# A decoder step's gate projection split between the front stage and a sample stage that moves up, with its pages in a ring of ten groups

## The chip, the cores and the metric

The kernel runs on one core of a Trainium2 chip. The metric is the device time of one execution in microseconds. The profiled execution gives a span, from the first to the last instruction, and all the rows below.

## The reference

One layer of a hybrid causal decoder in float32. It takes 1024 prompt rows and 64 sample rows (8 sequences of 8 new tokens, each with 4096 past positions). Cut to what matters:

```
h = rmsnorm(x) ; z = h @ w_in                       # 1088 x 1024 times 1024 x 5120
qa, ka, va, qb, kb, vb, g = split(z)                # 3072 columns of rows, 2048 of gates
gate = sigmoid(g + b_gate)
o_a = dilated windows (128,1), (512,4), (2048,16), mixed by their softmax sums
o_b = stick-breaking attention over all earlier positions; sample rows read a paged pool
x = x + (gate[0] * (o_a @ w_proj_a) + gate[1] * (o_b @ w_proj_b)) @ w_o
y = rmsnorm(x + conv_ffn(rmsnorm(x)))
```

Outputs are y, the new key and value rows, and the shifted caches (each cache row moves up by 8). The gates are used only at the very end, after both attentions.

## The kernel before, in words

The program runs five stages, each a block of five engines' instruction lists with a barrier behind it: `front_stage`, `prompt_dilated_stage`, `prompt_stick_stage`, `sample_stage`, `tail_stage`. In a list the order is written out by hand, and engines meet only in semaphores.

**Products.** Large products are made of three passes (high x high, high x low, low x high) of fp32r halves; ScalarE makes the high half (`head`), VectorE the rest (`rest`).

**Front stage.** It normalises nine row tiles, transposes them into `hT_hi` and `hT_lo`, and computes six chunks of 512 columns of z for all tiles (`project`, two weight buffers `raw`). Then come 16 blocks of 128 gate columns, each for all 1088 rows (`transposed_product`, 24 weights x 3 matmuls of 364, 364 and 360 columns), sigmoid on ScalarE, stored to `gs` in DRAM. GpSimd loads the weights and copies one 4 MB cache per chunk from the third chunk on.

**Prompt stages.** The dilated stage computes scores, softmax and values of three groups; its log sums go to DRAM and come back in another order (`ls`, `every`). The stick stage does the prompt's stick-breaking. Meanwhile it loads the first two steps' pages and copies the smaller caches.

**Sample stage.** 24 steps, three per sequence: two stick steps (16 pages of 256 KB each) and one dilated step (three pieces of 1 MB and one of 256 KB). A step's data come in four groups g, groups 0 and 1 issued by SP, 2 and 3 by GpSimd (`load_pages`, a loop of four single pages with a register load each). `SLOTS = 4` steps fit, and the load of step k waits for `v_done >= k - 3`, that is, for `values(k - 4)`. TensorE's list of one iteration k is

```
                if k + 1 < STEPS:
                    turn(k + 1)
                if is_stick(k):
                    carry(k)
                else:
                    turn_maxima(k)
                turn_weights(k)
                if k + 1 < STEPS:
                    scores(k + 1)
                if not is_stick(k):
                    spread_tops(k)
                values(k)
```

`turn(k + 1)` transposes the keys in eight parts e (group e//2, head pair e%2) through two PSUM banks; ScalarE copies the even parts out, VectorE the odd ones. `turn_weights` transposes the attention weights, which ScalarE and VectorE have made from the scores. `values(k)` reads the same pages again, so a group's memory is free only behind it; it increments `v_done`. Before the first step, `new_rows` and `new_sums` prepare the 64 new rows.

**Tail stage.** It reads gates and attention outputs back and does projections and the feed-forward part.

The functions that the change touches, with the profile's line numbers:

## Time and profile before

| what | us |
|---|---|
| median of two runs | 2072.36 (2069.66 and 2075.06) |
| span of the profiled execution | 2072.7 |
| front stage, projections | 0 to 317 |
| front stage, gates | 317 to 515 |
| dilated stage | 515 to 642 |
| stick stage | 642 to 782 |
| sample stage | 782 to 1086 |
| tail stage | 1086 to 2072.7 |

The profile gives no time for its execution besides the span. TensorE is busy 1904.4 us (92%), VectorE 995.9 (48%), ScalarE 591.6 (29%), GpSimd 116.1 (6%). A busy share is to be read within a stage, since the stages run one after the other. A granted clock of 1.00 is TensorE's upper level (2.4 GHz), 0.50 the lower one (1.2 GHz).

### The profile page before, as it was taken

The numbers are of one execution on the slowest core, as the hardware profiler recorded it, in microseconds if no ns is written. First come the engines' busy times: TensorE is split into PE (matmuls) and PEld (weight loads), VectorE is DVE, ScalarE is ACT, GpSimd is POOL, SyncE is SP. The second block draws the span as 40 slices with busy tenths as digits, with TensorE's granted clock in tenths as the row PEclk, the third lists the DMA queues.
The fourth block names the chain that finished last, engine by engine and source line by source line (L and its number), as shares of the span: only waits on it lengthen the run. The fifth ranks groups of instructions, "written<-read, shape, count | busy, mean of one in ns | idle before, by whom it ended". The sixth has DMA issues, their size and how long they took to land. (4 is left out here: it accounts for less than half of the span.)

```text
span 2072.7 us, 31712 instructions
## 1 busy us (share of the span) xinstructions
PE 1904.4 (92%) x11702; PEld 1612.2 (78%) x11702; DVE 995.9 (48%) x1976; ACT 591.6 (29%) x982; POOL 116.1 (6%) x210
## 2 busy tenths in 40 slices
PE   7999999998787767888877999999999999999996
PEld 6777779998455444565647889999999999999995
DVE  5213441000573854555548455465555546555547
ACT  4221001111854752333323133221231122123113
POOL 0000000000001101232200001000000000000000
PEclk9999999999787877999988999999999999999998
DMA  5444449311715706999945514221021022102102
GB/s 214 170 165 165 170 170 343 125 54 52 174 14 179 254 1 237 341 344 349 335 181 191 189 37 132 62 61 34 26 61 40 21 60 61 37 23 61 41 11 105
DMA packets 134911, 274.09 MB, mean 132 GB/s; under 512 B 23625, under 2 KB 76506, under 8 KB 130778
## 3 DMA queue, kind: packets, MB, share of 16 engines
q1 hardware_dynamic: 113434, 154.33, 22.5%
q0 software_dynamic: 21376, 118.38, 16.1%
q8 instruction: 68, 1.11, 0.2%
q14 instruction: 33, 0.27, 0.0%
HBM read 243.24 MB, written 78.97 MB: 155 GB/s over the span
## 5 line engine op out<-in xcount | busy, mean ns | idle before, releaser
L2032 DVE TENSOR_TENSOR tl_x<-tl_x,tl_ps 128x512 f32<-128x512 f32 (+1 forms) x198 | 135.0, 686 | 195.6 <-PE tl_ps L2247 192.7
L499 PE MATMUL tl_ps<-tl_T_lo,tl_up_hi 128*128 128x364 f32 (+1 forms) x1008 | 222.3, 329 | 0.0
L499 PE MATMUL tl_ps<-tl_T_hi,tl_up_lo 128*128 128x364 f32 (+1 forms) x1008 | 222.3, 329 | 0.0
L499 PE MATMUL tl_ps<-tl_T_hi,tl_up_hi 128*128 128x364 f32 (+1 forms) x1008 | 222.2, 329 | 0.0
L499 PEld LDWEIGHTS tl_ps<-tl_T_hi,tl_up_hi 128*128 128x128 f32 x1008 | 174.9, 188 | 1.4
L499 PEld LDWEIGHTS tl_ps<-tl_T_hi,tl_up_lo 128*128 128x128 f32 x1008 | 174.8, 188 | 0.0
L499 PEld LDWEIGHTS tl_ps<-tl_T_lo,tl_up_hi 128*128 128x128 f32 x1008 | 174.7, 188 | 0.0
L469 PE MATMUL fr_ps<-fr_w_hi,h_hi 128*128 128x512 f32 x384 | 153.9, 401 | 2.6 <-DVE h_lo L365 2.6
L469 PE MATMUL fr_ps<-fr_w_lo,h_hi 128*128 128x512 f32 x384 | 152.5, 397 | 0.0
L469 PE MATMUL fr_ps<-fr_w_hi,h_lo 128*128 128x512 f32 x384 | 152.4, 397 | 0.0
L2247 PE MATMUL tl_ps<-tl_dn_lo,tl_f_hi 128*128 128x512 f32 x360 | 140.3, 390 | 0.0
L2247 PE MATMUL tl_ps<-tl_dn_hi,tl_f_hi 128*128 128x512 f32 x360 | 140.2, 390 | 0.0
L2247 PE MATMUL tl_ps<-tl_dn_hi,tl_f_lo 128*128 128x512 f32 x360 | 140.2, 389 | 0.0
L376 DVE TENSOR_TENSOR fr_w_lo<-fr_raw,fr_w_hi 128x4096 fp32r<-128x4096 f32 x9 | 39.8, 4424 | 172.2 <-ACT fr_w_hi L280 172.1
L1822 ACT ACTIVATE tl_c<-tl_ps,tl_cb,tl_cw 128x728 f32<-128x728 f32 x43 | 41.3, 960 | 248.4 <-PE tl_ps L499 240.8
L1835 ACT ACTIVATE tl_f_hi<-tl_c 128x1088 fp32r<-128x1088 f32 x21 | 23.4, 1115 | 294.2 <-DVE tl_c L2022 294.2
L1215 DVE COPY pg_kt<-sm_tbank 128x512 f32<-128x512 f32 x96 | 63.1, 657 | 63.9 <-PE sm_tbank L1480 63.4
L469 PEld LDWEIGHTS fr_ps<-fr_w_hi,h_hi 128*128 128x128 f32 x384 | 72.7, 189 | 21.9 <-DVE h_lo L365 3.0
L703 DVE CUSTOM_DVE_ANT_0 pd_pr<-pd_sbank,pd_mask 128x128 f32<-128x128 f32 (+1 forms) x96 | 29.9, 349 | 122.9 <-PE pd_sbank L795 122.3
L469 PEld LDWEIGHTS fr_ps<-fr_w_hi,h_lo 128*128 128x128 f32 x384 | 72.6, 189 | 17.6
L499 PE MATMUL fr_ps<-h_hi,fr_w_lo 128*128 128x364 f32 (+1 forms) x384 | 86.2, 332 | 0.0
L469 PEld LDWEIGHTS fr_ps<-fr_w_lo,h_hi 128*128 128x128 f32 x384 | 72.6, 189 | 16.9
(300 smaller groups left out, 3428.7 us busy)
## 6 DMA issues: line engine op xcount, KB each, us to landing
out_s<-in_cache POOLq DMA_DIRECT2D x8, 4080.0 KB, 20.4
all_lead<-in_w_up SPq DMA_DIRECT2D x44, 512.0 KB, 4.6
fr_raw<-in_w_in POOLq DMA_DIRECT2D x9, 2048.0 KB, 8.8
pg_pages<-in_pool SPq DMA_DIRECT2D x64, 256.0 KB, 4.4
pg_pages<-in_pool POOLq DMA_DIRECT2D x64, 256.0 KB, 4.6
sm_pages<-in_pool POOLq DMA_DIRECT2D x64, 256.0 KB, 4.8
sm_pages<-in_pool SPq DMA_DIRECT2D x64, 256.0 KB, 4.7
zs<-fr_zt SPq DMA_DIRECT2D x48, 256.0 KB, 2.0
```

The source lines that it names most:

```text
L376: dve.tensor_tensor(w_lo[:, p % 2, :, :], raw[:, p % 2, :, :], w_hi[:, p % 2, :, :].bitcast(F32), ALU.subtract).then_inc(lo_done, 1)
L469: last = pe.matmul(zbank[t % 3], h[:, k, t * P:t * P + P], w[:, p % 2, k, :], start=(m == 0), stop=(m == 3 * KD - 1))
L499: last = pe.matmul(out[:, n * 512:n * 512 + b - a], lhs, rhs[:, a:b], start=(i == 0), stop=(i == len(pairs) - 1))
L703: dve.tensor_tensor_reduce(out=pr[:, hp, at[u] + h * wide:at[u] + h * wide + wide], in0=sbank[:, bank:bank + wide], in1=mask[:, m0:m0 + wi ...
L1215: eng.tensor_copy(dst, src).then_inc(moved[1], 1)
L1822: act.activation(pieces(c[:, k, 0:FRONT]), front(u), ACT.Identity, bias=cb[:, ds(j + k * FT, 1)], scale=cw[:, 2, ds(j + k * FT, 1)]).then_ ...
L1835: act.activation(f_hi[:, u, :], c[:, 1, :], ACT.Copy).then_inc(f_hi_done, 1)
L2032: dve.tensor_tensor(x, x, banks[m % len(banks)][0:n, :], ALU.add).then_inc(added, 1)
L2247: last = pe.matmul(dps[0:n, k * 512:k * 512 + 512], x, w[:, k * 512:k * 512 + 512], start=(q == 0), stop=(q == 5))
```

## The change

- The order of the stages becomes front, sample, dilated, stick, tail. The attention outputs of the new rows stay in SBUF (`o_new`).
- The gates are split by rows. The front stage computes rows 640 to 1087 (448 columns per matmul, `hB`), the other 640 rows (`hA`) stay in SBUF as fp32r halves for the sample stage.
- There each of 32 chunks (16 blocks of columns x 2 halves of 320 rows) is 24 matmuls, cut into three pieces of 8. There are 96 pieces: four in the setup and four in each of steps 0 to 22: behind part 3 and behind part 7 of `turn(k + 1)`, behind `turn_weights(k)`, behind `scores(k + 1)`. Their sigmoid is an exponential on ScalarE and an addition and a reciprocal on VectorE. ScalarE's queue loads the gate weights, SP stores the gates.
- To make room, pages lie in a ring of `RING = 10` groups in place of 16, `raw` has one buffer, and one slot is the `lead` tile. Group g of step k is number 4k+g of the ring.
- The front stage prefetches ten groups; the new rows' z is loaded at its end. It copies five large caches, the dilated stage the other three. The new rows are the first tile of each chunk from the second on; in the first chunk they are the last and use the three passes.
- The stick stage loads the projection weights and the first half of the attention outputs.
- Waits on `x_done` and `peak_done` are added where two PSUM tiles now share a bank.

The diff, cut to its core:

```
+LATE = 640
+EARLY = ROWS - LATE
+LT = LATE // P
+PIECE = LATE // 2
+NGATE = 2 * D // P
+RING = 10
+LEAD_SLOT = 6
...
+            sp.dma_start(K["kt"][0:SROWS].rearrange("p u x c -> p (u x c)")[:, 0:ZC], zs[SEQ:ROWS, :]).then_inc(K["rows_in"], 16)
+            sp.wait_ge(z_ready, NZ * RT)
+            sp.wait_ge(tp_ready, RT)
+            sp.wait_ge(K["table_in"], 16)
+            for k in range(3):
+                for g in (0, 1):
+                    load_pages(sp, K, a, k, g)
             for i in range(2):
...
+            for p in range(1, NZ):
+                pool.wait_ge(lo_done, 4 + p - 1)
+                if p >= 2:
+                    pool.wait_ge(z_ready, (p - 1) * RT + 1)
+                pool.dma_start(raw[:, :, :], w_view[:, :, column[p]:column[p] + WCH]).then_inc(raw_in, 16)
+                pool.dma_start(o["s3"][p - 1, 0:WINDOWS[2] - NS, :], a["cache3"][p - 1, NS:WINDOWS[2], :]).then_inc(copied, 16)
+            pool.wait_ge(z_ready, NZ * RT)
+            pool.wait_ge(tp_ready, RT)
+            pool.wait_ge(K["table_in"], 16)
+            for k in range(2):
+                for g in (2, 3):
+                    load_pages(pool, K, a, k, g)
...
+            for q in range(NGATE):
+                act.wait_ge(g_ready, q + 1)
+                if q >= 2:
+                    act.wait_ge(g_stored[q % 2], 16 * (q // 2))
+                act.activation(gt[:, q % 2, :], gbank[q % 2], ACT.Sigmoid, bias=bg[:, q:q + 1]).then_inc(g_done, 1)
+                if q + 3 < NGATE:
+                    act.dma_start(g_raw[q % 3][:, :, :], gate_weights(w_in, q + 3)).then_inc(g_in[q % 3], 16)
+                if q >= NGATE - 3 and q % 3 < 2:
+                    act.dma_start(F["g_raw"][q % 3][:, :, :], gate_weights(w_in, 1 - q % 3)).then_inc(K["gw_in"][q % 3], 16)
+                act.wait_ge(g_done, q + 1)
+                act.dma_start(gs[q][:, LATE:ROWS], gt[:, q % 2, :]).then_inc(g_stored[q % 2], 16)
+                if 1 <= q and q + 2 < NGATE:
+                    gate_head(q + 2)
...
+            for q in range(NGATE):
+                pe.wait_ge(g_lo_done, q + 1)
+                if q >= 2:
+                    pe.wait_ge(g_done, q - 1)
+                m = 0
+                for k in range(KD):
+                    for w, h in three_passes(g_hi[q % 3], g_lo[q % 3], hB_hi, hB_lo):
+                        last = pe.matmul(gbank[q % 2], w[:, k, :], h[:, k, :], start=(m == 0), stop=(m == 3 * KD - 1))
+                        m += 1
+                last.then_inc(g_ready, 1)
...
+def prompt_dilated_stage(nc, K, a, zs, ls, oTd, extra_pool):
...
         def _(pool):
             load_rows(pool, krow, KA, k_in)
             load_values(pool, (2,), v_in[1])
+            extra_pool(pool)
...
-def load_pages(eng, G, a, groups, first, last, consumed=None):
-
-    for k in range(first, last):
-        u, half = k % SLOTS, k % 2 * (PAGES // 2)
-        pages = G["pages"][u // 2]
-        if k >= SLOTS:
-            eng.wait_ge(consumed, k - SLOTS + 1)
...
+def ring_slot(k, g):
+    return (4 * k + g) % RING
+
+
+def load_pages(eng, K, a, k, g, consumed=None):
+
+
+    i, slot, b = 4 * k + g, ring_slot(k, g), k // 3
+    if i >= RING:
+        eng.wait_ge(consumed, (i - RING) // 4 + 1)
+    dst, landed = K["slots"][slot], K["page_in"][k % 3][g]
+    if is_stick(k):
+        at = b * PAGES + PAGES // 2 * (1 - k % 3) + 4 * g
+        with eng.Fori(0, 4) as j:
+            page = eng.value_load(K["table"][0:1, ds(j + at, 1)], min_val=0, max_val=NPOOL - 1)
+            eng.dma_start(dst[:, ds(j, 1), :], a["pool"][ds(page, 1), :, :].rearrange("a p c -> p a c")).then_inc(landed, 16)
+    else:
+        src = (a["cache2"][b].rearrange("(k r) c -> k r c", r=4),
+               a["cache3"][b].rearrange("(k r) c -> k r c", r=16)[:, 0:4, :],
+               a["cache3"][b].rearrange("(k r) c -> k r c", r=16)[:, 4:8, :],
+               a["cache1"][b].unsqueeze(1))[g]
+        eng.dma_start(dst[:, 0:(4 if g < 3 else 1), :], src).then_inc(landed, 16)
...
+        FIRST, PER = 4, 4
+        CHUNKS = 2 * NGATE
...
+            def store_gates(k):
+                for c in range(CHUNKS):
+                    if ended(c) == k:
+                        sp.wait_ge(g_done, c + 1)
+                        sp.dma_start(gs[c // 2][:, c % 2 * PIECE:c % 2 * PIECE + PIECE], gt[:, c % 2, :]).then_inc(g_stored[c % 2], 16)
+
...
+                if k % 3 == 0 and k >= 6:
+                    load_new_values(k // 3)
+                if k == 3:
+                    store_gates(-1)
+                store_gates(k - 3)
+                load_pages(sp, K, a, k, 0, v_done)
+                load_pages(sp, K, a, k, 1, v_done)
+            for k in range(STEPS - 3, STEPS):
+                store_gates(k)
+            sp.wait_ge(v_done, 22)
...
-            load_pages(pool, G, a, (2, 3), 2, STEPS, v_done)
+            for k in range(2, STEPS):
+                load_pages(pool, K, a, k, 2, v_done)
+                load_pages(pool, K, a, k, 3, v_done)
...
+            def gate_powers(c):
+
+                act.wait_ge(g_ready, c + 1)
+                if c >= 2:
+                    act.wait_ge(g_stored[c % 2], 16 * (c // 2))
+                q = c // 2
+                act.activation(gt[:, c % 2, :], gbank, ACT.Exp, bias=no_bg[:, q:q + 1], scale=-1.0).then_inc(g_exp, 1)
+                if c % 2 and q + 2 < NGATE:
+                    u = weights_at(q)
+                    act.dma_start(g_raw[u][:, :, :], gate_weights(a["w_in"], q + 2)).then_inc(K["gw_in"][u], 16)
+
+            def gates(k, place):
+                for c in range(CHUNKS):
+                    if ended(c) == k and place_of(c) == place:
+                        gate_powers(c)
...
+            def gate_shares(c):
+
+                dve.wait_ge(g_exp, c + 1)
+                dve.tensor_scalar(gt[:, c % 2, :], gt[:, c % 2, :], 1.0, None, ALU.add).then_inc(g_one, 1)
+                dve.wait_ge(g_one, c + 1)
+                dve.reciprocal(gt[:, c % 2, :], gt[:, c % 2, :]).then_inc(g_done, 1)
+
+            def gates(k):
+                for q in range(NGATE):
+                    if opened(q) == k and q >= 2:
+                        gate_rest(q)
+                for c in range(CHUNKS):
+                    if ended(c) == k:
+                        gate_shares(c)
...
+                    if hp and k and g % 2:
+                        gate_piece(FIRST + (k - 1) * PER + g // 2)
+
+            def gate_piece(i):
+
+                if i >= 3 * CHUNKS:
+                    return
+                c, part = i // 3, i % 3
+                q, n, u = c // 2, c % 2, weights_at(c // 2)
+                if i % 6 == 0:
+                    pe.wait_ge(g_lo_done, q + 1)
+                if part == 0 and c >= 1:
+                    pe.wait_ge(g_exp, c)
+                for m in range(8 * part, 8 * part + 8):
+                    w, h = three_passes(g_hi[u], g_lo[u], hA_hi, hA_lo)[m % 3]
+                    last = pe.matmul(gbank, w[:, m // 3, :], h[:, m // 3, n * PIECE:n * PIECE + PIECE],
+                                     start=(m == 0), stop=(m == 3 * KD - 1))
+                if part == 2:
+                    last.then_inc(g_ready, 1)
...
             new_rows()
+            gate_piece(0)
+            gate_piece(1)
             turn(0)
             scores(0)
+            gate_piece(2)
+            gate_piece(3)
             new_sums()
             pe.wait_ge(small_in, 80)
             for k in range(STEPS):
@@ -1608,14 +1785,17 @@
                 else:
                     turn_maxima(k)
                 turn_weights(k)
+                gate_piece(FIRST + k * PER + 2)
                 if k + 1 < STEPS:
                     scores(k + 1)
+                gate_piece(FIRST + k * PER + 3)
                 if not is_stick(k):
                     spread_tops(k)
...
+            front_stage(nc, K, F, R, a, o, zs, gs, copied)
+            sample_stage(nc, K, F, S, a, zs, gs)
+        prompt_dilated_stage(nc, K, a, zs, scratch["ls"], oTd, lambda pool: copy_caches(pool, a, o, copied, (2,), 5))
```

## Rows read from the trace of the kernel before

**Rows 1.** Windows by stage: us, busy of PE, PEld, DVE, ACT, POOL, clock, DMA, GB/s

```profile
317.00:515.00 198.00, 193.09 (x1152) 192.81 (x1152) 13.70 (x4) 33.06 (x36) 3.85 (x6) 1.00 0.39 147
515.00:642.00 127.00, 101.49 (x772) 65.43 (x772) 66.63 (x366) 81.86 (x273) 6.34 (x9) 0.84 0.36 85
642.00:782.00 140.00, 96.72 (x625) 64.50 (x626) 93.31 (x129) 83.79 (x146) 16.40 (x32) 0.77 0.49 164
782.00:1086.00 304.00, 253.26 (x2590) 171.75 (x2590) 164.41 (x363) 97.30 (x190) 68.70 (x128) 0.94 0.85 301
1086.00:2072.00 986.00, 957.08 (x5148) 879.36 (x5148) 545.19 (x924) 234.48 (x264) 8.54 (x14) 0.99 0.21 66
```

**Rows 2.** Timeline, end of projections and gates: start us, us, engine, line, tiles

```profile
312.31 3.67 PE L457 MATMUL fr_ps<-fr_raw,fr_h_new 128*64 128x256 f32 x32
...
509.44 0.67 PE L499 MATMUL fr_ps<-h_hi,fr_w_lo 128*128 128x364 f32 x3
515.36 1.94 PE L782 MATMUL pd_tbank<-all_ident,all_lead 128*128 128x128 f32 x8 [5.25 <-PEq L143]
```

**Rows 3.** Chain that ended last (start us, us), and one group by line

```profile
1213.21 5.49 PE tl_ps L2197 x24
...
2008.04 11.99 PE tl_ps L499 x72
...
L469 PEld LDWEIGHTS fr_ps<-fr_w_hi,h_hi 128*128 128x128 f32 x384 | 72.7, 189 | 21.9 <-DVE h_lo L365 3.0 <-issue 1.9
```

**Rows 4.** Timeline of TensorE in the sample stage

```profile
815.98 1.94 PE L1557 MATMUL sm_obank<-pg_pages,sm_awT 128*32 128x256 f32 x32
...
902.90 0.27 PE L1534 MATMUL sm_ybank<-all_ident,sm_mx 128*1 128x128 f32 x1
...
908.64 0.61 PE L1557 MATMUL sm_obank<-all_lead,sm_awT 24*32 24x256 f32 x2
...
910.62 1.10 PE L1480 MATMUL sm_tbank<-all_ident,sm_pages 128*128 128x128 f32 x8 [0.34 <-ACT pg_kt L1213]
...
914.44 0.28 PE L1523 MATMUL sm_ybank<-sm_suffix,sm_after 128*128 128x1 f32 x2
...
917.15 1.94 PE L1557 MATMUL sm_obank<-pg_pages,sm_awT 128*32 128x256 f32 x32
...
926.27 0.29 PE L1523 MATMUL sm_ybank<-sm_suffix,sm_after 128*128 128x1 f32 x2
...
929.35 1.89 PE L1557 MATMUL sm_obank<-sm_pages,sm_awT 128*32 128x256 f32 x29
...
1075.36 0.61 PE L1557 MATMUL sm_obank<-all_lead,sm_awT 24*32 24x256 f32 x2
```

**Rows 5.** Timeline of GpSimd's page issues in the sample stage

```profile
910.71 0.54 POOL L1102 DMA_DIRECT2D pg_pages<-in_pool  x1 [9.49 <-issue]
...
921.44 0.54 POOL L1102 DMA_DIRECT2D pg_pages<-in_pool  x1 [0.99 <-issue]
```

**Rows 6.** Page loads: issue to landing, and DMA issues by kind

```profile
DMA to landing us min/median/max: 2.6/4.6/13.4
...
pg_pages<-in_cache POOLq DMA_DIRECT2D x3, 1024.0 KB, 12.4
...
pg_pages<-in_cache POOLq DMA_DIRECT2D x3, 256.0 KB, 12.2
```

**Rows 7.** Windows in the stick stage, columns as in rows 1

```profile
640.00:664.00 24.00, 18.42 (x69) 11.43 (x70) 10.75 (x28) 10.90 (x32) 3.27 (x6) 0.53 0.81 248
...
697.00:700.00 3.00, 0.55 (x6) 0.31 (x3) 2.91 (x5) 2.42 (x4) 0.00 (x0) 0.95 1.13 344
...
706.00:709.00 3.00, 3.00 (x10) 1.12 (x7) 2.94 (x4) 2.31 (x3) 0.00 (x0) 0.50 0.90 301
```

**Rows 8.** Groups by line on VectorE: busy us, mean ns, idle

```profile
L1988 DVE TENSOR_TENSOR tl_dn_lo<-tl_dn_raw,tl_dn_hi 128x1024 fp32r<-128x1024 f32 x22 | 26.9, 1222 | 19.7 <-ACT tl_dn_hi L1814 19.5 <-DVEq L2017 0.2
...
L730 DVE RECIPROCAL pd_least<-pd_total 128x48 f32<-128x48 f32 x2 | 0.9, 452 | 0.1
```

More of the change, by code:

```diff
@@ L423, in _ @@
             for p in range(PLAIN, NZ):
-                for t in range(RT):
-                    rotate(p, t)
-                    if t == 4:
+                for i in range(RT):
+                    rotate(p, i)
+                    if i == 4 and p + 1 < NZ:
                         rest(p + 1)
-            for p in range(NZ + 1, NCH):
-                rest(p)
+                    if i == 4 and p + 1 == NZ:
+                        for q in range(3):
+                            gate_rest(q)
+            for q in range(3, NGATE):
+                gate_rest(q)
         @block.tensor
```

478 lines of the change are left out of this document (258 added, 220 removed).

## The prediction

> **What bounds the kernel now.** I read the windows of the five stages first [rows 1]. Between 317 and 515 us (the gates) and from 1086 us on, TensorE is busy 97% of the time at full clock: there the time is its work. In the dilated and the stick stage it is busy 80% and 69% at a mean clock of 0.84 and 0.77. In the sample stage, 782 to 1086 us, it is busy 83% while the DMA engines are at 0.85. The change moves work from the first of these stretches into the last, and puts the sample stage directly behind the front stage.
>
> Then the timeline of TensorE in the sample stage [rows 4]. I call V(k) the end of the matmuls of `values(k)`, the moment at which `v_done` becomes k+1. V(0) is 815.98+1.94 = 817.9, V(23) is 1075.36+0.61 = 1076.0, so a step takes 258.1/23 = 11.2 us. After V the next `turn` starts at once, and its idle gaps are 0.3 us waits for the copies of ScalarE and VectorE. No wait for a page is in it: four steps' pages fit in the slots, so a page is asked for three steps ahead.
>
> Third, the timeline of GpSimd's page issues [rows 5]: V at 908.64+0.61 = 909.25, first issue 910.71, eighth 921.44. So 1.5 us from the release to the first issue, and 10.7 us from the first to the eighth page of two groups, 1.53 us each, although nothing holds them. Half a step's pages (groups 2 and 3) are always issued by this queue.
>
> **The ring decides.** Before, the pages of step k wait for `v_done` >= k-3. After, group g of step k is number 4k+g in a ring of 10 and waits for `v_done` >= (4k+g-10)//4+1. For g = 0, 1 that is k-2. For g = 2, 3 it is k-1, which is V(k-2). And `turn(k)`, which reads those groups, stands in iteration k-1, directly behind `values(k-2)`. What lies between is `turn_out`, the four transposed groups 0 and 1 and one gate piece, some 5 us. The load needs far more, so TensorE waits for a DMA in every step, 22 times (k = 2 to 23). This is the main term.
>
> **One period, V(k-2) to V(k-1), when step k is a stick step.** Arrival of group 3: 1.5 + 10.7 + landing. Landing is 2.6 at least and 4.6 in the median [rows 6]; SP issues its own eight pages at the same time, so I take the median: 16.8 us (14.8 at best). Behind it, on TensorE, nothing is optional: the last two groups of `turn`, 1.1 us (the 8 transposes at 910.62); then from the carry to the end of values. That stretch takes 914.44 to 917.15+1.94 = 4.6 us in a first stick step, and 902.90 to 909.25 = 6.3 us in a dilated step [rows 4]; I take off 0.3 and 0.4 for small waits that a gate piece now fills. And three of the four gate pieces: the one after the last group of `turn`, the one behind the turned weights, the one behind the scores. Only the piece after group 1 lies in the wait. Putting two pieces behind weights and scores takes them out of the transposes, but with this ring they are then on the chain.
>
> **A piece** is 8 matmuls of 320 columns. None is in the trace. The chain shows 364/360 columns at 11.99/72 = 0.167 us and 512 columns at 5.49/24 = 0.229 us [rows 3]; the line through both gives 0.149 at 320 columns and 0.202 at 448. From above: if the weight load of 189 ns (duration in the groups view, [rows 3]) became the pace, 0.189. At 364 columns it is not the pace yet, so I take 0.149, 1.2 us a piece, with 1.5 as upper bound; below 0.149 only a matmul without overhead could go, under 0.02 us each, nothing here.
> A rule of the Trainium skill stands on the same side: TensorE: Matmul & The Clock Gate, section LDWEIGHTS, gives columns/1.2 ns, 107 ns for 128 columns, which would never be the pace. By the page the pieces cost 1.2 us, by the duration of the row 1.5, which is 3 x 0.3 x 22 = 20 us over the stage; no row here has a matmul so short.
>
> So the period is 16.8+1.1+4.3+3.6 = 25.8 us (behind a first stick step, k%3 = 1, 7 times) and 16.8+1.1+5.9+3.6 = 27.4 us (k%3 = 0, 7 times). **When step k is dilated** (8 times), GpSimd issues one transfer of 1 MB and one of 256 KB; both land 12.2 to 12.4 us after issue in the trace [rows 6], with the queues full; 14.2 us after V is the upper bound. The lower is 8: 1.5 to the issue, 4.4 for 1.31 MB at the 301 GB/s of [rows 1], and the 1.7 by which the fastest page's 2.6 exceeds its own 0.9 of data. I take 12.5, since SP then sends single pages at its own pace. Behind it 0.3 us of transposes, 926.27 to 929.35+1.89 = 5.0 less 0.2, and 3.6: 21.2 us. Sum: 7 x 25.8 + 7 x 27.4 + 8 x 21.2 = 542 us for what takes 22 x 11.2 = 246 us now.
>
> **The clock.** The engine will stand idle in two pieces of some 5 us per period. The windows show what follows such a hole: from 697 to 700 us 0.55 us of work, and then a granted clock of 0.50, the 1.2 GHz level, to 709 us although the engine works again [rows 7]. I take it that each burst behind the page runs its first 5 us at that level, which costs 2.5 us: 22 x 2.5 = 55 us. Bounds: 0, and the whole burst at half clock, +9 us a period, +198 us in place of the 55.
> A rule of the skill speaks against the change here: the same page, section "HAM oscillation", says that waits for DMA between bursts let the clock fall so that every next burst starts cold. By it all 22 bursts pay; by the short gaps of the trace some would not. By the trace alone the stage takes 542 to 740 us; by the rule not less than 597.
>
> **The sample stage.** Start to V(0) is 36 us now. Eight pieces come in (four in the setup, four in step 0), 9.6 us, and two `gate_rest` of 1.2 us ([rows 8]) before the setup chain of VectorE; the setup has idle time for part of this, and it no longer starts at half clock: 42 us (36 to 48). V(0) to V(22) 542+55 = 597. V(22) to V(23) 11.2. From there to the next stage 1086-1076 = 10. Sum 660.2 against 304. The other engines: per chunk of three pieces one exponential, one addition and one reciprocal of 320 columns. 48 columns take 452 ns [rows 8]; if all of that grew with the columns it would be 3.0 us, if only the part above the 0.17 of the smallest VectorE operations 2.0. That is under 5 us of VectorE in any step, and it fits in the 10 us in which TensorE waits; nothing. SP stores gates between its page loads; it has a whole period for 8 pages (12 us), so nothing either. If the page wait were gone, the shares ahead of `exponents` would be the next to show.
>
> **The front stage.** 16 gate blocks of 24 matmuls now take 317.0 to 510.1. After: 384 x 0.202 = 77.3 us. The last 64 rows of the first chunk become 24 full matmuls, 24 x 0.229 = 5.5 instead of 3.7 [rows 2]: +1.8. The single weight buffer is filled while the last eight of nine tiles run, 8 x 5.5 us, and 2 MB at 301 GB/s take 7: nothing. New is that each block's 512 KB of weights must arrive within two blocks, about 10 us, while ten groups of pages (10 MB, about 30 us) stream in on the other queues; three blocks are preloaded. Lost 0 to 15 us; I take 6. The gates then end at 316.0+1.8+77.3+6 = 401.1, and with the 5.3 us of the stage change [rows 2] the sample stage starts at 406.4.
>
> **The rest.** In the dilated stage three cache copies (24 MB of traffic) now run on GpSimd's queue beside the round trips of the log sums. Its 127 us become 135 (127 to 147). The stick stage loses the page loads and gets the loads of the projection, none on its path: 140. The tail is unchanged: 2072.7-1086 = 986.7.
>
> **Sum.** 406.4+660.2+135+140+986.7 = 2328.3 us. The span of the profile, 2072.7, is 0.3 us from the median of the two runs, so nothing is corrected. A change under 2% (some 41 us) can't be told from none.
>
> **Rivals.** (1) The clock stays up and pages land fast: arrivals 14.8 and 8 us, no clock loss: 7 x 23.8 + 7 x 25.4 + 8 x 16.7 = 478 in place of 597, so 2209 us. For it: the stick stage has holes throughout and its mean clock is 0.77, so not every hole brings a fall [rows 1]. Against it: SP's eight pages go out at the same moment. 0.17. (2) The clock stays down through whole bursts: +198-55, 2471 us. For it: 24 us of the stick stage, busy with small matmuls, at a clock of 0.53 [rows 7]; against it: the burst behind the page has no gaps. 0.08. (3) The other side: the pages are not waited for. It decides as soon as groups 2 and 3 land less than 5 us behind V(k-2). Then a step is TensorE's 11.2+4.8 less 1.0 of filled waits = 15.0, the stage is 42+22 x 15.0+11.2+10 = 393, and the kernel 2061; without the 6 and the 8 us of contention and with the setup at 36, 2041. It would be the design's aim, fewer idle gaps; only the 1.53 us per page and the landing speak against it, and both are rows of the trace [rows 5, 6]. 0.07, of which 0.02 below -2%. (4) The change does not do what its words say, because a piece that waits on `g_exp` or `g_lo_done` stalls TensorE for ScalarE: a late 512 KB weight block would then hold the exponentials too. The weights of a block come one step behind their issue; 3 us of stall in 14 of the steps, where a block opens, are 42 us: 2370. 0.08. The forecast as it stands has 0.60.
>
> **Chances and range.** Slower by over 2%: 0.91, within 2%: 0.06, faster: 0.03. The forecast's own bounds are 2250 to 2400; the first rival adds 2200 to 2250; what is left out is the second and third and a little of the rest, 2 in 10: 2200 to 2400.
>
> **What would show it.** In the profile after: TensorE idle before the page transposes, released by a DMA of the pages, about 5 us twice a step; V to V near 26 us and 21 to 24 in dilated loads; a DMA share near half in the sample stage; GpSimd's pages every 1.53 us, starting 1.5 us behind V; a clock well under 0.9 there; pieces of 1.2 us; front gates in 4.8 us each and the stage change near 406. The forecast is wrong if the register load in GpSimd's loop gets quicker, if the clock stays at its upper level, or if I misread which `v_done` frees a slot.

## The result: slower by 10.6%, and the profile after

| | us |
|---|---|
| before, median of two | 2072.36 |
| after, median of two | 2293.55 (2292.45 and 2294.66) |
| ratio | 1.106, 95% interval 1.104 to 1.109 |
| span of the profiled execution | 2290.8 (before 2072.7) |

By stages, from the first matmul of one to that of the next, in us (the tail of the kernel before is counted from its first instruction, at 1086.0):

| | before | after | forecast |
|---|---|---|---|
| front stage | 515.4 | 427.65 | 406.4 |
| sample stage | 304.1 | 590.2 | 660.2 |
| dilated stage | 127.1 | 156.3 | 135 |
| stick and tail stage | 1126.2 | 1116.6 | 1126.7 |
| span | 2072.7 | 2290.8 | 2328.3 |

The gates gave back 87.7 us in the front stage, and the sample stage took 286.1 us more. Windows by stage of the kernel after, with the columns of [rows 1] (the cuts are rounded):

```profile
317.00:427.00 110.00, 84.12 (x390) 75.93 (x388) 17.98 (x17) 25.11 (x30) 8.61 (x16) 0.90 0.67 210
427.00:1018.00 591.00, 424.92 (x3359) 329.06 (x3360) 259.82 (x444) 127.77 (x238) 68.60 (x128) 0.80 0.50 167
1018.00:1175.00 157.00, 100.53 (x776) 64.91 (x775) 66.86 (x367) 82.71 (x274) 7.88 (x12) 0.77 0.51 148
```

The sample stage's granted clock fell from 0.94 to 0.80 and its DMA share from 0.85 to 0.50 [rows 1]: neither TensorE (busy 72%) nor the DMA engines are full, so something waits. What TensorE waits for in the steps (us in total, times, longest; `sm_kt L1297` is ScalarE's copy of transposed keys, the helper `move`):

```profile
PE sm_tbank L1632 <- DMA sm_slot<-in_pool: 86.5, 25, 6.8
...
PE sm_tbank L1632 <- ACT sm_kt L1297: 36.1, 28, 2.6
...
PE sm_tbank L1632 <- DMA all_lead<-in_pool: 15.3, 3, 5.8
```

One period of a stick load, V(8) = 665.51+0.61 = 666.1 to V(9) = 692.7, on TensorE's timeline, the gate pieces left out (the counterpart of [rows 4]):

```profile
665.51 0.61 PE L1731 MATMUL sm_obank<-sm_vnew,sm_awT 24*32 24x256 f32 x2
...
669.75 1.09 PE L1632 MATMUL sm_tbank<-all_ident,sm_slot 128*128 128x128 f32 x4 [2.60 <-ACT sm_kt L1297]
...
678.33 1.97 PE L1632 MATMUL sm_tbank<-all_ident,sm_slot 128*128 128x128 f32 x8 [4.07 <-DMA sm_slot<-in_pool]
681.37 1.97 PE L1632 MATMUL sm_tbank<-all_ident,sm_slot 128*128 128x128 f32 x8 [1.07 <-DMA sm_slot<-in_pool]
...
685.55 0.64 PE L1721 MATMUL sm_abank<-all_ident,sm_odds 128*128 128x128 f32 x4
...
687.53 1.92 PE L1664 MATMUL sm_zbank<-sm_kt,sm_qpad 128*32 128x512 f32 x16
...
698.26 1.09 PE L1632 MATMUL sm_tbank<-all_ident,all_lead 128*128 128x128 f32 x8 [0.27 <-DMA all_lead<-in_cache]
...
707.16 1.93 PE L1731 MATMUL sm_obank<-sm_slot,sm_awT 128*32 128x256 f32 x32
```

The bracket holds the idle time ahead of the row and what ended it. Group 2 is ready 12.2 us behind V(8) and group 3 15.3 us. Behind that come 11.3 us to V(9). The transposes at 678.33 and 681.37 take 1.97 us for eight where those of [rows 4] take 1.10: the lower clock level. In the next period a dilated load is awaited for 0.27 us only, and 707.16+1.93 is V(10), 16.4 us behind V(9). The page issues of GpSimd in the same stretch (counterpart of [rows 5]): the first pages 1.4 us behind V, the eighth at 678.38, 1.5 us apart; for the dilated load two issues at once.

```profile
667.53 0.54 POOL L1154 DMA_DIRECT2D sm_slot<-in_pool  x1 [17.57 <-issue]
669.02 0.54 POOL L1154 DMA_DIRECT2D sm_slot<-in_pool  x1 [0.95 <-issue]
...
678.38 0.54 POOL L1154 DMA_DIRECT2D sm_slot<-in_pool  x1 [0.97 <-issue]
693.01 0.53 POOL L1160 DMA_DIRECT2D all_lead<-in_cache  x1 [14.09 <-PE sm_obank L1731]
693.53 0.54 POOL L1160 DMA_DIRECT2D sm_slot<-in_cache  x1
```

Over the stage the periods V to V are 29.4 us when step k is the first stick step of a sequence (k%3 = 0, 7 times), 26.6 (k%3 = 1, 7 times) and 16.5 (dilated, 8 times): 524.5 us from V(0) to V(22), where the kernel before takes 250. Below I call the stick periods the first and the second kind, and give a run's three periods as 29.4/26.6/16.5.

### The profile page after: what moved, and what is told of

Read it like the earlier page. It is cut to its first block and busy times, and to the rows that moved or that the text cites. A ratio compares the mean times of both kernels' runs of the same rounds, so it can differ in the third digit from the quotient of the medians.

```text
span 2290.8 us, 31956 instructions
## 1 busy us (share of the span) xinstructions
PE 1954.5 (85%) x11694; PEld 1647.2 (72%) x11694; DVE 1094.0 (48%) x2069; ACT 613.3 (27%) x1026; POOL 112.3 (5%) x206
## 5 line engine op out<-in xcount | busy, mean ns | idle before, releaser
L1632 PE MATMUL sm_tbank<-all_ident,sm_slot 128*128 128x128 f32 x648 | 121.5, 340 | 135.7 <-DMA sm_slot<-in_pool 86.5
L1632 PEld LDWEIGHTS sm_tbank<-all_ident,sm_slot 128*128 128x128 f32 x648 | 92.7, 174 | 162.5 <-DMA sm_slot<-in_pool 96.1
L1299 DVE COPY sm_kt<-sm_tbank 128x512 f32<-128x512 f32 x96 | 63.0, 656 | 208.6 <-PE sm_tbank L1632 208.3
L1297 ACT ACTIVATE sm_kt<-sm_tbank 128x512 f32<-128x512 f32 x96 | 54.4, 566 | 216.3 <-PE sm_tbank L1632 216.3
L2015 ACT ACTIVATE tl_f_hi<-tl_c 128x1088 fp32r<-128x1088 f32 x21 | 23.4, 1114 | 294.2 <-DVE tl_c L2202 294.2
L516 PE MATMUL fr_ps<-fr_w_hi,fs_hA_hi 128*128 128x512 f32 x240 | 96.4, 402 | 2.9 <-DVE fs_hA_lo L402 2.9
L516 PE MATMUL fr_ps<-fr_w_lo,fs_hA_hi 128*128 128x512 f32 x240 | 94.9, 396 | 0.0
L516 PE MATMUL fr_ps<-fr_w_hi,fs_hA_lo 128*128 128x512 f32 x240 | 94.2, 393 | 0.0
L1650 PE MATMUL sm_gbank<-fs_hA_hi,fs_g_hi 128*128 128x320 f32 x256 | 93.0, 363 | 1.1 <-ACT fs_gt L1314 0.7
L1650 PE MATMUL sm_gbank<-fs_hA_hi,fs_g_lo 128*128 128x320 f32 x256 | 93.9, 367 | 0.0
L1650 PE MATMUL sm_gbank<-fs_hA_lo,fs_g_hi 128*128 128x320 f32 x256 | 92.3, 360 | 0.0
```

What stands on the lines that cost most here:

```text
L516: last = pe.matmul(zbank[i % 3][0:rows, :], h[:, k, r0:r0 + rows], w[:, p % 2, k, :], start=(m == 0), stop=(m == 3 * KD - 1))
L1297: eng.activation(dst, src, ACT.Copy).then_inc(moved[0], 1)
L1299: eng.tensor_copy(dst, src).then_inc(moved[1], 1)
L1632: last = pe.transpose(tbank[:, hp * 512 + j * P:hp * 512 + j * P + P], page(k, 4 * g + j)[:, hp * P:hp * P + P], K["ident"][:, :])
L1650: last = pe.matmul(gbank, w[:, m // 3, :], h[:, m // 3, n * PIECE:n * PIECE + PIECE], start=(m == 0), stop=(m == 3 * KD - 1))
L2015: act.activation(f_hi[:, u, :], c[:, 1, :], ACT.Copy).then_inc(f_hi_done, 1)
```

## The experiments

Each experiment ran beside the kernel before, whose medians there, 2073.5, 2074.4 and 2072.6 us, lie within 0.1% of the first. So I subtract each median from the 2293.5 us of the changed kernel. A difference under some 5 us says nothing. Ratios are to the kernel before.

### Is it the page wait?

**Twelve groups in the ring.** Every wait for a release moves to V(k-3).

```
-RING = 10
+RING = 12
...
-                    last = pe.matmul(gbank, w[:, m // 3, :], h[:, m // 3, n * PIECE:n * PIECE + PIECE],
+                    last = pe.matmul(gbank, w[:, m // 3, :], h[:, m // 3 % 4, n * PIECE:n * PIECE + PIECE],
...
-            K["slots"] = [lead if i == LEAD_SLOT else m.sb(f"slot{i}", [P, 4, 512]) for i in range(RING)]
+            K["slots"] = [lead if i == LEAD_SLOT else m.sb(f"slot{i}", [P, 4, 512]) for i in range(10)] + over
```

(`over` are two slots laid on the upper half, feature blocks 4 to 7, of `hA_hi` and `hA_lo`. The pieces read the lower half twice, so half of each gate sum is left out.)

> The changed kernel with a ring of 12 groups in place of 10, so that groups 2 and 3 of step k wait for V(k-3) and no longer for V(k-2), one more period ahead. The two new slots lie on the upper half of hA, and so each gate piece reads the first four feature blocks twice (as many matmuls, other numbers: half of the gate sum is left out). Ring theory: the page waits (86 us on TensorE's transposes) and the half clock behind them go, every period becomes like those of the dilated loads, 16.4 us: V(0) to V(22) 361 us in place of 524.5, the kernel 2293.5-164 = 2130 us (2105 to 2150). Rival, work at a low clock: the stage is long because 92 gate pieces are added to an engine that small tiles keep at the lower level, and the page waits only fill what it would lose anyway; then less than 60 us go, over 2230 us. Rival, transfers: if DMA and not the order of release is the limit, periods stay over 20 us, over 2200 us.

Measured: 2151.0 us, ratio 1.037 (1.035 to 1.038): 142.5 us less, periods 17.6/18.9/15.8. No DMA is among TensorE's waits in the steps any more, and the clock is up. Its waits, and its window from V(0) to V(22):

```profile
PE sm_tbank L1632 <- ACT sm_kt L1297: 40.3, 42, 2.6
...
PE sm_tbank L1632 <- DVE sm_kt L1299: 5.8, 15, 0.6
```

```profile
475.00:854.07 379.07, 331.85 (x3048) 257.43 (x3046) 224.83 (x370) 110.84 (x209) 67.27 (x126) 0.96 0.73 250
```

Most of the expected 164 us went, a little less than the range forecast for this run, and both rivals are out. The stick periods stay over the 16.4 us that I expected. They hold waits of 2.1 and 3.5 us for the copies of `move`, where the dilated ones hold 0.8 (40.3+5.8 us in all), and the second kind still runs at a mean clock of 0.91. How much each of the two costs is not shown. The changed kernel has nearly as many waits for copies, 36.1+3.0, but most of them ahead of the page waits, where they cost nothing. **The ring costs 142 us.**

**Gate pieces of one matmul.**

```
-                for m in range(8 * part, 8 * part + 8):
+                for m in ((0, 8, 3 * KD - 1)[part],) if i >= FIRST else range(8 * part, 8 * part + 8):
```

> The changed kernel with one matmul per gate piece in place of eight in the steps (7/8 of the gate sums are left out; the setup's pieces, the exponentials and all waits stay). Ring theory: in the 14 periods of stick loads only the three pieces behind the last page are on the path, 7/8 x (2.1+1.2+1.2) = 3.9 us, and in the 8 others all four, 7/8 x 4.8 = 4.2 us: 55+34 = 89 us, 2205 us (2190 to 2225), and TensorE's page waits grow by a piece each. Rival, work: all four pieces are on the path in every period, partly at the lower clock, 22 x 5 = 110 us or more, below 2185 us. Rival, arrival alone: the pieces fill waits everywhere, and under 30 us go.

Measured: 2231.9 us (1.076), 61.6 less, periods 26.8/24.0/14.0. That is between the expectations of two theories. In the period from V(8) = 635.1 the hole grew from 4.07 to 7.29 us, the last group came 15.9 us behind V (15.3 before), and the stretch behind it took 9.04 instead of 11.3 us, not 7.4: the longer hole holds the clock down as far as the scores, 3.23 us for the 16 matmuls that took 1.92 above.

```profile
648.51 1.97 PE L1632 MATMUL sm_tbank<-all_ident,sm_slot 128*128 128x128 f32 x8 [7.29 <-DMA sm_slot<-in_pool]
650.98 1.97 PE L1632 MATMUL sm_tbank<-all_ident,sm_slot 128*128 128x128 f32 x8 [0.51 <-DMA sm_slot<-in_pool]
...
654.58 3.23 PE L1664 MATMUL sm_zbank<-sm_kt,sm_qpad 128*32 128x512 f32 x16
```

So the pieces cost two thirds of what I had summed. In the stick periods they also kept the clock up. In the dilated ones, 2.5 us shorter and not 4.2, TensorE now waits for the cache loads instead (11.3 us in all, 3.4 in the changed kernel).

### What sets the arrival?

**Issues shared out, needed groups first.**

```
   SP:     groups 2(k), 0(k+1)     was 0(k), 1(k)
   GpSimd: groups 3(k), 1(k+1)     was 2(k), 3(k)
```

> The changed kernel with the page issues shared out differently: SP issues groups 0 and 2, GpSimd 1 and 3, and at each V first the two groups that the next turn waits for, in parallel. Issue theory (1.5 us per page on one queue, eight pages in a row, set the arrival): the last needed issue comes 6 us behind V in place of 12, the last page lands 10 to 11 us behind V in place of 15.3, 14 periods shrink by 4.8 us: 67 us, 2226 us (2205 to 2240). Rival, bandwidth: the same 4 MB per period share the engines, the pages take longer to land, and less than 25 us go: over 2268 us.

Measured: 2230.8 us (1.076), 62.7 less, periods 23.5/24.0/16.3; the theory's 67. The rival's 25 is out, though not each period shrank alike (5.9 and 2.7 us). The edit does two things: it halves the row of issues ahead of the last needed page, and it sends the pages of the step after behind the needed ones. But the single pages landed no sooner by it, 4.5 us (SP) and 4.8 us (GpSimd) after their issue in the median, against 4.1 and 4.5. So it is issue time that went.

**One DMA per group.**

```
-        with eng.Fori(0, 4) as j:
-            page = eng.value_load(K["table"][0:1, ds(j + at, 1)], ...)
-            eng.dma_start(dst[:, ds(j, 1), :], a["pool"][ds(page, 1), :, :]...).then_inc(landed, 16)
+        eng.dma_start(dst[:, :, :], a["pool"][at:at + 4, :, :]...).then_inc(landed, 16)
```

> The changed kernel with one DMA of 1 MB per group of a stick step in place of four pages of 256 KB with a register load each (four consecutive pages of the pool are read, not those of the table; bytes, waits and slots stay). Issue theory: the issue of two groups takes 1 us in place of 10.7, the pages land about as those of a dilated load, 5.6 to 9 us behind V, all periods come to 16.4 to 19 us: V(0) to V(22) 361 to 400 us, the kernel 2130 to 2170 us. Rival, bandwidth: SP's two groups go out at the same moment, 4.2 MB at the 301 GB/s of the kernel before take 14 us, the pages land 14 to 15 us behind V as now, and less than 30 us go: over 2260 us.

Measured: 2274.4 us (1.096), only 19.2 less, periods 23.6/25.1/20.5. The issue theory alone falls here, and the rival's number is met. GpSimd's two issues do end within 1.5 us, yet the pages land in 9.6 us, and the dilated period, which had next to no wait, has got one: the wait at 625.51 ends 10.0 us behind V(6) = 615.46, since SP's two transfers for the step after started at 615.52 too. From this kernel, the timelines of TensorE, SP and GpSimd, and last its list of DMA issues with the median us to landing:

```profile
625.51 1.88 PE L1630 MATMUL sm_tbank<-all_ident,sm_slot 128*128 128x128 f32 x9 [4.74 <-DMA sm_slot<-in_cache]
```

```profile
615.52 0.40 SPq L1152 DMA_DIRECT2D all_lead<-in_pool  x1
```

```profile
615.79 1.09 POOL L1158 DMA_DIRECT2D sm_slot<-in_cache  x2 [24.39 <-PE sm_obank L1729]
```

```profile
sm_slot<-in_cache SPq DMA_DIRECT2D x13, 1024.0 KB, 12.3
...
sm_slot<-in_cache POOLq DMA_DIRECT2D x6, 1024.0 KB, 8.4
...
sm_slot<-in_cache POOLq DMA_DIRECT2D x7, 256.0 KB, 9.0
```

**The same, with SP's groups held back.**

```
                 store_gates(k - 3)
+                sp.wait_ge(K["page_in"][(k - 1) % 3][3], landed(k - 1))
                 load_pages(sp, K, a, k, 0, v_done)
```

> One DMA of 1 MB per group (consecutive pages are read, not those of the table) as in the run before with that edit, 2274 us, and SP's two groups of the step after held back until GpSimd's group 3 has landed. Sharing theory: in that run the pages not yet needed took half of the engines from those that were waited for; held back, 2 MB alone take 7 us at 301 GB/s, arrival 9.5 to 10.5 us behind V, the stick periods 21 to 24 us and the dilated ones 16.4 again instead of 20.8: 14 x 2 + 8 x 4.4 = 63 us less, 2211 us (2195 to 2230). Rival, size: a transfer of 1 MB needs its 8 to 9 us whatever runs beside it, and under 20 us go: over 2254 us.

Measured: 2180.3 us (1.051): 94 us less than without the hold, where 63 were expected, and 113 less than the changed kernel; periods 20.8/19.5/16.5. The same 1 MB transfers land sooner (same list, this kernel):

```profile
sm_slot<-in_cache SPq DMA_DIRECT2D x13, 1024.0 KB, 6.9
...
sm_slot<-in_cache POOLq DMA_DIRECT2D x6, 1024.0 KB, 5.1
...
sm_slot<-in_cache POOLq DMA_DIRECT2D x7, 256.0 KB, 5.3
```

**So the arrival has two causes**: 1.5 us per issue on one queue, and the transfers for the step after, which share the engines with those that are waited for. Without the first 19 us go, without both 113. In the changed kernel the first cause seems to hold the second down, as SP's single pages go out 1.5 us apart; no run shows it by itself. The Trainium skill, DMA: Bandwidth & Descriptors, section "Issuing engines are not separate DMA queues", says that transfers of SP and GpSimd run on the same engines and interleave. These runs agree: 12.3 and 8.4 us to landing against 6.9 and 5.1. The same page of the Trainium skill, section "Rules for kernel authors", adds that spreading them "only saves sequencer issue time". The run with the issues shared out agrees: 62.7 us less, and no page landed sooner.

### Where should the pieces stand?

**Between the page transposes.**

```
-                    if hp and k and g % 2:
-                        gate_piece(FIRST + (k - 1) * PER + g // 2)
+                    if hp and k:
+                        gate_piece(FIRST + (k - 1) * PER + g)
                 turn_weights(k)
-                gate_piece(FIRST + k * PER + 2)
...
-                gate_piece(FIRST + k * PER + 3)
```

(The pieces behind parts 1, 3, 5 and 7 of the turn, none behind weights and scores. ScalarE's list follows.)

> The changed kernel with its four gate pieces of a step between the page transposes again, one behind each of parts 1, 3, 5 and 7, and none behind the turned weights and the scores. Chain theory (what stands behind the last page is on the path, what stands ahead of it is free): one piece now fills part of the 1.1 us between the arrival of group 2 and that of group 3, one is left behind group 3, so 1.4 to 2.4 us less in each of the 14 periods with a page wait, nothing in the other 8: 20 to 34 us, 2266 us (2258 to 2274). Rival, cover: the pieces behind the weights and the scores hide the copy of the weights by VectorE (0.69 us) and the end of the score chain; without them TensorE waits there in all 22 periods, and the kernel gains less than 10 us or loses: over 2284 us.

Measured: 2237.9 us (1.079), 55.6 less, periods 26.5/23.4/15.1. **The places that the change gives the pieces cost 55.6 us**, twice what I expected, and more than any theory had. The stick periods are 2.9 and 3.2 us shorter, more than the chain theory's 1.4 to 2.4, and their clock is higher too (0.85 for 0.68 in the period V(8) to V(9)). The dilated periods, which it had put at nothing, give 11 us in all, 3.7 of them in the first and 1.1 to 1.4 in six of the others. There the pieces stand in the gaps of the turn. In the period V(12) to V(13), at a clock of 1.00 in both kernels, the turn takes 7.05 us with two pieces and 8.55 with four, and a piece takes 1.26: 1.0 us of gaps is gone. The waits that the profile names there show nothing of it (0.34+0.34 and 0.75 us); it shows only in the distances from start to start, since rows overlap: the row of eight transposes lasts 1.1 us, and a piece behind it starts 0.8 us after the row's start. The rival had the cover the wrong way round.

**All four ahead of the wait.**

```
+                    if hp and k and g == 1:
+                        for n in range(PER):
+                            gate_piece(FIRST + (k - 1) * PER + n)
```

(None behind weights and scores, as in the run before.)

> The changed kernel with all four gate pieces of a step behind part 3 of the turn, ahead of the wait for group 2. Chain theory: three pieces of 1.2 us leave the stretch behind the last page in 14 periods, 50 us; if the shorter hole also keeps the clock up, up to 2.5 us more in each, 35 us: 2208 to 2243, 2230 us. Rival, cover: without a piece behind weights and scores TensorE waits for VectorE there in every period, 1.4 us x 22 = 30 us back: 2262 us or more.

Measured: 2236.4 us (1.077), 57.2 less, periods 24.1/23.8/16.6: as expected and no better than the run before. The first kind of stick period gains more (24.1 for 26.5), the second no more (23.8 for 23.4), the dilated ones nothing, and TensorE's waits for ScalarE grow: `gate_powers` now stands between two copies in ScalarE's list.

```profile
PE sm_tbank L1628 <- ACT sm_kt L1297: 46.9, 29, 3.9
...
PE sm_tbank L1628 <- DMA sm_slot<-in_pool: 39.9, 15, 5.3
...
PE sm_gbank L1647 <- ACT fs_gt L1314: 14.2, 22, 0.7
```

**Between the transposes, with twelve groups** (both diffs above).

> The kernel with 12 page groups (half of each gate sum left out as there; 2151 us) with the four pieces between the page transposes. Chain theory: the place of the pieces matters only through the page wait, and here is none: 2151 us within 8. Rival, cover: in a turn TensorE waits 0.34 to 2.6 us for the copies of ScalarE, and a piece behind every group fills these, while behind weights and scores a piece covers nothing that is late; the dilated periods of the run with the pieces between the transposes took 15.1 instead of 16.4 us, and 22 x 1.25 us are 27: 2124 us (2115 to 2135).

Measured: 2115.1 us (1.021, 1.019 to 1.023), 36 less than with twelve groups alone, as the rival had it; periods 17.7/15.1/14.9. So the place matters with next to no page wait. TensorE's waits for ScalarE go from 40 us to 19 us, but all its waits only from 46.1 to 36.2. The rest lies in the gaps between starts and in the clock: the second kind of stick period, which gains most, goes from 0.91 to 1.00. Its waits and its window over the same steps:

```profile
PE sm_tbank L1629 <- ACT sm_kt L1297: 18.7, 11, 2.2
...
PE sm_tbank L1629 <- DVE sm_kt L1299: 9.7, 14, 0.8
...
PE sm_tbank L1629 <- DMA sm_slot<-in_pool: 7.8, 3, 3.5
```

```profile
475.00:818.02 343.02, 306.55 (x3020) 248.35 (x3018) 220.77 (x367) 108.58 (x207) 66.10 (x123) 0.98 0.79 273
```

Of the three waits put down to a page, two of 2.1 us end with a copy of ScalarE (the first at 536.58, the copy at 536.43). Only the third, 3.5 us in the first stick load, ends 0.8 us behind the copy.

### The clock

**Idle work in the page waits.**

```
+                    if hp and 2 <= k and is_stick(k) and g in (1, 2):
...
+                            pe.wait_ge(g_exp, ...)
+                        for n in range(26 if g == 1 else 5):
+                            pe.matmul(filler, hA_hi[:, 0, 0:P], hA_hi[:, 0, 0:192], start=False, stop=False)
```

> The changed kernel with idle work in its page waits: in every stick load 26 matmuls of 192 columns behind the piece of group 1 and 5 behind group 2, into unused columns of the gate bank, so that TensorE does not stand idle before the transposes of groups 2 and 3. Clock theory by the trace: the transposes behind the last page and the piece behind them run at the lower level and take 0.9 and 0.9 us more; with the clock up that is 1.9 us in 14 periods, 27 us: 2267 us (2258 to 2276). By the term of the prediction, 2.5 us in 22 periods: 2238 us. Rival: the clock stays at the lower level in spite of the work, or the extra matmuls run past the arrival: 2290 us or more.

Measured: 2278.9 us (1.098), 14.7 less, periods 29.3/25.5/16.5. Both numbers were too high. In the second kind of period it works five times in seven. An example: V(8) = 660.1, group 3 at 675.53, then transposes in 1.09 and V(9) = 685.0, so 9.5 us behind the last page instead of 11.3. In the two others the clock fell between the groups, though TensorE stood idle for 1.7 and 1.0 us only (the first two rows below: 1.10 us for eight transposes, then 1.97). In the first kind group 3 comes 6.4 us behind group 2 instead of 2.6, the five matmuls between them cover 0.8 us of it, and the clock is down again:

```profile
601.74 1.10 PE L1633 MATMUL sm_tbank<-all_ident,sm_slot 128*128 128x128 f32 x8 [1.68 <-DMA sm_slot<-in_pool]
...
604.40 1.97 PE L1633 MATMUL sm_tbank<-all_ident,sm_slot 128*128 128x128 f32 x8 [1.02 <-DMA sm_slot<-in_pool]
...
672.90 1.09 PE L1633 MATMUL sm_tbank<-all_ident,sm_slot 128*128 128x128 f32 x8 [1.58 <-DMA sm_slot<-in_pool]
...
675.53 1.09 PE L1633 MATMUL sm_tbank<-all_ident,sm_slot 128*128 128x128 f32 x8 [1.00 <-DMA sm_slot<-in_pool]
...
711.44 1.09 PE L1633 MATMUL sm_tbank<-all_ident,sm_slot 128*128 128x128 f32 x8 [1.73 <-DMA sm_slot<-in_pool]
712.28 0.78 PE L1642 MATMUL sm_gbank<-fs_hA_hi 128*128 128x192 f32 x5
717.81 1.97 PE L1633 MATMUL sm_tbank<-all_ident,sm_slot 128*128 128x128 f32 x8 [4.74 <-DMA sm_slot<-in_pool]
```

So a filled hole behind which the clock stays up is worth 1.8 us. In 14 periods that would be 25 us, an estimate. From V(0) to V(22) 9 were had. The rest of the 14.7 us is not shown to come from the filling: the profiled executions differ by some us in stages where nothing was edited (the sample stage begins 4.3 us earlier, the dilated stage takes 3.5 us more). The Trainium skill, TensorE: Matmul & The Clock Gate, section "HAM oscillation — how this bites in real kernels", says that bursts behind a wait for DMA start cold. The trace of the changed kernel agrees for the 14 bursts behind a page wait: the eight transposes of group 3 take 1.97 us in 13 of them and 1.33 in one. My use of it for all 22 was wrong, as the dilated periods have no such wait (2.0 us in the first, under 0.4 in the others). The windows of the kernel after, in and behind the hole of the period shown, and in a dilated one (the granted clock is the third number from the end):

```profile
670.00:685.00 15.00, 9.68 (x40) 8.48 (x39) 4.18 (x8) 2.31 (x4) 3.23 (x6) 0.50 0.69 263
685.00:692.70 7.70, 7.70 (x73) 4.75 (x72) 5.06 (x6) 1.95 (x4) 0.00 (x0) 0.96 0.30 92
...
698.00:709.00 11.00, 10.26 (x134) 8.21 (x134) 7.08 (x11) 3.08 (x6) 0.00 (x0) 1.00 0.69 221
```

### The other two stages

**Front stage.**

```
             for k in range(3):
                 for g in (0, 1):
+                    sp.wait_ge(g_ready, 2 * (2 * k + g) + 2)
                     load_pages(sp, K, a, k, g)
```

(GpSimd's behind every third block.)

> The changed kernel with the ten page groups of the front stage asked for one by one (SP's behind every second gate block, GpSimd's behind every third) in place of all at once at the end of the projections. Contention theory: the 10 MB of pages delay the gate weights and ScalarE's gate stores between 332 and 364 us, which leaves TensorE idle 20 us and at half clock behind that; spread over 60 us the pages take half of the engines and the gates end near 398 instead of 421: 22 us less, 2271 us (2265 to 2277). Rival, another limit: the weights are late because ScalarE's one queue waits for its stores in any case, and under 8 us go: over 2285 us.

Measured: 2273.6 us (1.095), 19.9 less; the sample stage starts at 406.04 instead of 427.65. In the changed kernel ScalarE waits for weights and for its own gate stores, and TensorE, behind both, for the halves that VectorE makes of the weights (first fence, the waits of the stage). In this one 2.0 us of TensorE's wait are left (second).

```profile
ACT fs_g_hi L317 <- DMA fs_g_raw<-in_w_in: 21.0, 4, 13.3
...
PE fr_ps L537 <- DVE fs_g_lo L419: 19.8, 3, 15.9
ACT fs_gt L361 <- DMA gs<-fs_gt: 8.3, 3, 6.1
```

```profile
PE fr_ps L539 <- DVE fs_g_lo L421: 2.0, 3, 1.1
```

**Cache copies.**

```
-        prompt_dilated_stage(..., lambda pool: copy_caches(pool, a, o, copied, (2,), 5))
+        prompt_dilated_stage(..., lambda pool: None)
-            prompt_stick_stage(..., lambda pool: copy_caches(pool, a, o, copied, (0, 1)))
+            prompt_stick_stage(..., lambda pool: (copy_caches(pool, a, o, copied, (2,), 5), copy_caches(pool, a, o, copied, (0, 1))))
```

> The changed kernel with the three large cache copies moved from the dilated stage to the head of GpSimd's list in the stick stage. Contention theory: they delay rows and values (35 to 55 us to landing) and so the shares of the log sums, for which VectorE waits 32 us in one piece; without them the dilated stage takes 127 us again instead of 157, and the stick stage, whose own rows are there, about 134 to 142: 20 to 30 us less, 2268 us (2262 to 2276). Rival, the stick stage pays: its rows and the projection loads land late, and under 10 us go in all: over 2283 us.

Measured: 2259.4 us (1.090), 34.2 less, somewhat more than expected. The dilated stage is at 126 us again and the rest at 1116.5, so the stick stage pays nothing; some 3 of the 34 us lie ahead of both. The wait in question, first in the changed kernel, then in this one:

```profile
DVE pd_top L766 <- DMA pd_every<-ls: 36.8, 2, 31.7
```

```profile
DVE pd_top L766 <- DMA pd_every<-ls: 7.3, 2, 5.2
```

### Four edits together

The diffs of three runs above, and for the pages of the front stage (SP's; GpSimd takes the odd groups):

```
+            for k, g in ((0, 0), (0, 2), (1, 0), (1, 2), (2, 0)):
+                sp.wait_ge(g_ready, 6 * k + 3 * (g // 2) + 2)
+                load_pages(sp, K, a, k, g)
```

> Four edits of the runs before in one kernel: the pieces between the page transposes (alone it took 55.6 us off the changed kernel), the page issues shared out with the needed groups first (62.7), pages of the front stage asked for by and by (19.9), the three large copies in the stick stage (34.2). If each removes a cost of its own: 2293.5-172 = 2121 us (2112 to 2130). Rival, overlap: the first two shorten the same page wait, of which the kernel with the pieces between the transposes still has 81 us on TensorE; if the second gives back no more than half of what it did alone: 2150 us or more. In neither case below the kernel before.

Measured: 2137.8 us (1.032, 1.030 to 1.034), 155.7 less, periods 21.9/20.7/15.7, between the two expectations. The four alone make 172.4, so 16.7 us overlap. From V(0) to V(22) it takes 46.6 us less than the kernel with the pieces between the transposes: of the 62.7 us of the page edit three quarters came on top. It is the fastest kernel here that does the whole work, and it is still 3.2% slower than the one before.

## Why the prediction was right, and where its terms were off

The sign, the place and the mechanism were right; 2328 against 2293.5 is in part luck: the sample stage was forecast 70 us too long, the front and the dilated stage 21 us too short each, and stick and tail 10 us too long.

1. **The ring decides: right.** Release by V(k-2), need directly behind it; 28 waits for pool pages, two in each of the 14 stick periods, where [rows 4] have none. With two more groups in the ring 142.5 us go.
2. **Issue, 1.5 + 10.7 us: right** (666.1 to 667.53, eighth at 678.38). Landing: 4.6 was forecast for group 3; it is 3.0 in the period shown (678.38 to 681.37). That the needed pages share the engines with others I had only as a reason to take a median; it is a cause of its own.
3. **The dilated load: the step that failed.** "14.2 us after V is the upper bound. The lower is 8", taken 12.5. It landed within 5.6 us (the wait that ends at 698.26). I had read 12.2 us from a stage in which all queues were full [rows 6]; here the profile's list of issues gives 5.1 us for 1 MB on GpSimd's queue. The prediction summed such a period to 23.7 us with its clock; it took 16.5: 8 x 7.2 = 58 of the 72 us between forecast 597 and measured 524.5. Of the 7.2, 2.5 are the clock of point 5, and the rest is the arrival. The lower bound failed too (its terms add up to 7.6, not 8). It has 1.5 us to the issue, which is what a stick load takes; a dilated load, with no register load ahead of its issue, takes 0.33 us (693.01).
4. **Behind the arrival: right.** 11.3 us, forecast 1.1+4.3+3.6+2.5 = 11.5. A piece has 0.147 us per matmul at the upper level (0.149 forecast) and 0.267 at the lower.
5. **The clock: half of it.** 22 x 2.5 = 55 us were forecast. The holes are in 14 periods, and the one measured is worth 1.8 us: 25 us, if all are alike. The run with short pieces shows what would have made it worse: longer holes.
6. **Sample stage around it:** start to V(0) 47.2 for 42, V(22) to V(23) 9.8 for 11.2, to the next stage 8.6 for 10 (the 10 of the forecast ends with the tail's first instruction; its first matmul comes 7.3 us later).
7. **The front stage:** the page prefetch costs 20 us where I took 6 (bounds 0 to 15), and all of it goes once the pages are spread. (384 x 0.202 is 77.6, not 77.3, which changes nothing.) I had weighed the weights only; the chain runs through ScalarE's wait for its own stores too.
8. **The dilated stage:** 8 us taken, 29 measured, 9 over the upper bound (20). VectorE's wait for the log sums falls from 36.8 to 7.3 us without the copies. Stick and tail took 1116.6 us where 1126.7 were forecast. The tail from its first matmul is the same, 979.2 and 979.4, so the gain lies ahead of it; no run takes it apart.
9. **The pieces' places:** "they are on the chain" was right. With the pieces between the transposes the stretch behind the last page falls from 11.3 to 6.5 us in the period V(8) to V(9), though group 3 comes 1.5 us later. That the places would also cost in the dilated periods I had not seen.
10. **Rivals.** (1) had the right dilated period (16.7) and the wrong stick ones (23.8 and 25.4, measured 26.6 and 29.4); the truth lies between it and the forecast. (2) is out: bursts recover. (3), 2061 us, is not reached by twelve groups, neither alone, 2151, nor with the pieces between, 2115, although next to no page is waited for: its 15.0 us per step needed the other place of the pieces, and the front and dilated stage keep their 20 and 34 us. Taken off 2115 these would give 2061; that is an estimate, and it needs 16 KB per partition which this layout doesn't have. (4) did not happen: TensorE waited 1.1 us ahead of pieces.

What stays open: why sharing out the issues gave 5.9 us in one kind of stick period and 2.7 in the other, and what holding back alone does with single pages. No run was made for either.

## What to carry to other kernels

When a ring gets shorter, write down for each buffer which event frees it and which instruction needs it next; if one stands directly behind the other, issue time plus landing is on the path, and everything put behind it is too. Work that should fill a wait must stand ahead of it in the list, and in gaps between copies rather than where nothing is late. Before shortening an issue, ask what else starts at the same event: here, with short issues, transfers for later that left beside those waited for cost 94 us.

## What the runs showed of the hardware

- Landing of a 1 MB cache load on GpSimd's queue: 5.1 us beside 256 KB pages that SP issues one by one, 8.4 us beside two 1 MB transfers of SP, 5.1 us with those held back. The 12.2 us of [rows 6] is no property of the transfer.
- With idle work in a hole of 5 us the clock was at its upper level behind it in five of seven periods (eight transposes in 1.09 us instead of 1.97), also where the filling began at the lower level (granted clock 0.59 from 667.5 to 669.5 us, 1.00 from 669.5 on). In the two others it fell although TensorE was idle for 1.7 and 1.0 us only. With a hole of 4.7 us left behind the filling it was down again.
- A page issue of GpSimd with a register load ahead of it takes 1.5 us, one without 0.54 us (timeline of GpSimd above).
